# Sparse attention beside retention: values multiplied in transposed form, gate projected transposed, and a new order of scores, retention squares and first work

## The diff under test

- The attention's values: `v_att` (64 columns) is the weight and the transposed probabilities move (128 columns), where before the probabilities (128 columns) were the weight and 64 columns of values moved. The output is transposed, two heads in the two halves of the partitions.
- The attention's gate is projected transposed, so its group n holds 128 gate columns of all tokens; it is scaled by a row `half_rstd_row`, that is made with four transposes, an evacuation and a GpSimd copy. The attention's half of `mix` is then transposed already, and its 16 transposes go.
- The softmax's 1/sum is applied to the probabilities ahead of their transposes: a reciprocal on VectorE and two scalings on ScalarE for each step. The outputs of blocks 0 and 1 are copied to `qT` until the gates are there.
- The attention gate comes before the retention gate.
- In a slot TensorE does scores, retention, values and transposes of the probabilities in this order; before it was values, retention scores, transposes, scores, retention outputs. ScalarE squares the retention outputs ahead of copying the transposed probabilities and of scaling.
- Of the first work: row tile 3 is loaded after tile 2 and squared by ScalarE, not VectorE; the second half of the row norms moves behind the first rotation on GpSimd; lo·hi goes before hi·lo; a split moves behind two scalings. The rotation signals before `kz` is made.
- 3 top-k rounds per slot until slot 15 (before: 17), then 2; the reciprocal stands behind the first of them.

```diff
...
           ("ret_v", BASE + IDX_W + 2 * RH * RQK, RH * RV),
-          ("ret_gate", BASE + IDX_W + 2 * RH * RQK + RH * RV, RH * RV),
-          ("att_gate", 3 * ATT_W, ATT_W)]
+          ("att_gate", 3 * ATT_W, ATT_W),
+          ("ret_gate", BASE + IDX_W + 2 * RH * RQK + RH * RV, RH * RV)]
...
-RET0 = MT * C_RG
+RET0 = MT * C_AG
+STASHED = 2
...
-        n = min(4 if g <= 9 else 3 if g <= 17 else 2, ROUNDS * (MT - 1) - done)
+        n = min(4 if g <= 9 else 3 if g <= 15 else 2, ROUNDS * (MT - 1) - done)
...
-            load_rows(3)
...
             load_rows(2)
+            load_rows(3)
...
                 pe.wait_ge(xlo_done, k + 1)
+                for m in range(MT):
+                    pe.matmul(z_bank(m)[:, 0:IDX_W], xT_lo[:, k, m * P:(m + 1) * P], split_unit(w_hi, u)[:, kk, :],
+                              start=False, stop=False)
                 if u < BY_K and kk == 0:
                     pe.wait_ge(wlo_first[u], 1)
                 else:
                     pe.wait_ge(wlo_done, u + 1)
                 for m in range(MT):
-                    o, t = z_bank(m)[:, 0:IDX_W], slice(m * P, (m + 1) * P)
-                    pe.matmul(o, xT_hi[:, k, t], split_unit(w_lo, u)[:, kk, :], start=False, stop=False)
-                    mm = pe.matmul(o, xT_lo[:, k, t], split_unit(w_hi, u)[:, kk, :], start=False, stop=False)
+                    mm = pe.matmul(z_bank(m)[:, 0:IDX_W], xT_hi[:, k, m * P:(m + 1) * P], split_unit(w_lo, u)[:, kk, :],
+                                   start=False, stop=False)
                 return mm
...
+                    if c == C_AG:
+                        e = slice(m * P, (m + 1) * P)
+                        pe.matmul(o, hi[:, kk, e], xT_hi[:, k, :], start=first, stop=False)
+                        pe.matmul(o, lo[:, kk, e], xT_hi[:, k, :], start=False, stop=False)
+                        mm = pe.matmul(o, hi[:, kk, e], xT_lo[:, k, :], start=False, stop=last)
+                        continue
...
+            def turn_rstd():
+                pe.wait_ge(rstd_spread, 1)
+                pe.wait_ge(t_evac, 3 * MT)
+                pe.wait_ge(klo_done, MT)
+                for m in range(MT):
+                    mm = pe.transpose(mid_ps[:, m * P:(m + 1) * P], junk[:, m * P:(m + 1) * P], ident)
+                mm.then_inc(rstd_turned, 1)
...
             def values(s):
                 b, p = s // PAIRS, s % PAIRS
-                if p == 0 and b >= 1:
-                    pe.wait_ge(y_att_psum, b)
-                for hh in range(2):
-                    h = 2 * p + hh
-                    pe.wait_ge(pt_evac, 2 * s + hh + 1)
-                    for j in range(b + 1):
-                        mm = pe.matmul(att_ps[:, h * HD:(h + 1) * HD], probT[:, hh, j * P:(j + 1) * P],
-                                       v_att[:, j, h * HD:(h + 1) * HD], start=(j == 0), stop=(j == b))
+                if p == 0 and 1 <= b <= STASHED:
+                    pe.wait_ge(y_stashed, b)
+                elif p == 0 and b > STASHED:
+                    pe.wait_ge(att_mixed, b)
+                pe.wait_ge(pt_evac, 2 * s + 2)
+                for j in range(b + 1):
+                    for hh in range(2):
+                        h = 2 * p + hh
+                        mm = pe.matmul(att_ps[64 * hh:64 * hh + 64, p * P:(p + 1) * P], v_att[:, j, h * HD:(h + 1) * HD],
+                                       probT[:, hh, j * P:(j + 1) * P], start=(j == 0), stop=(j == b))
                 mm.then_inc(pv_done, 1)
...
-                    pe.wait_ge(exp_done, 2 * s + hh + 1)
+                    pe.wait_ge(p_scaled, 2 * s + hh + 1)
...
+                pe.wait_ge(kz_done, n + 1)
...
             def transpose_mix(m):
-                pe.wait_ge(att_mixed, m + 1)
                 pe.wait_ge(ret_mixed, m + 1)
                 pe.wait_ge(pt_evac, 2 * steps_before_mix(m))
-                for half in range(2):
-                    if m >= 1:
-                        pe.wait_ge(mixlo_done, 2 * (m - 1) + half + 1)
-                    for j in range(KH):
-                        e = (KH * half + j) * P
-                        mm = pe.transpose(trans_ps[half][:, j * P:(j + 1) * P], mix[:, m, e:e + P], ident)
-                    mm.then_inc(mixT_mm, 1)
+                if m >= 1:
+                    pe.wait_ge(ret_lo_done, m)
+                for j in range(KH):
+                    e = ATT_W + j * P
+                    mm = pe.transpose(trans_ps[1][:, j * P:(j + 1) * P], mix[:, m, e:e + P], ident)
+                mm.then_inc(mixT_mm, 1)
...
                 retention = RET0 <= g < RET0 + 2 * MT
-                if 0 <= g - ATT0 - 2 < STEPS:
-                    values(g - ATT0 - 2)
+                if 0 <= g - ATT0 < STEPS:
+                    scores(g - ATT0)
                 if retention and (g - RET0) % 2 == 0:
                     ret_scores((g - RET0) // 2)
-                if 0 <= g - ATT0 - 1 < STEPS:
-                    transpose_probs(g - ATT0 - 1)
-                if 0 <= g - ATT0 < STEPS:
-                    scores(g - ATT0)
                 if retention and (g - RET0) % 2:
                     n = (g - RET0) // 2
                     if n == 1:
                         pe.wait_ge(qx_done, MT)
                     ret_out(n)
+                if 0 <= g - ATT0 - 2 < STEPS:
+                    values(g - ATT0 - 2)
+                if 0 <= g - ATT0 - 1 < STEPS:
+                    transpose_probs(g - ATT0 - 1)
...
+                    if i < MT:
+                        act.wait_ge(az_done, i + 1)
+                        act.activation(th[:, :], attT[:, i, :], ACT.Tanh).then_inc(tanh_done, 1)
+                    else:
+                        act.activation(th[:, :], src[:, :], ACT.Tanh, scale=half_rstd[:, m:m + 1]).then_inc(tanh_done, 1)
...
+            def scale_probs(s):
+                b = s // PAIRS
+                act.wait_ge(rden_done, s + 1)
+                for hh in range(2):
+                    pr = prob[:, hh, 0:cols(b)]
+                    act.activation(pr, pr, ACT.Copy, scale=rden[:, s % 2, hh:hh + 1]).then_inc(p_scaled, 1)
+            def stash_y(b):
+                act.wait_ge(pv_done, PAIRS * (b + 1))
+                act.wait_ge(q_lo_done, b + 1)
+                act.activation(qT[:, :, b * P:(b + 1) * P], att_ps[:, :].rearrange("p (a t) -> p a t", a=PAIRS),
+                               ACT.Copy).then_inc(y_stashed, 1)
...
+            def att_hi(m):
+                t = slice(m * P, (m + 1) * P)
                 act.wait_ge(proj_done, GROUPS - MT + m + 1)
-                for half in range(2):
-                    act.wait_ge(mixT_mm, 2 * m + half + 1)
-                    act.activation(xT_hi[:, KH * half:KH * (half + 1), m * P:(m + 1) * P],
-                                   trans_ps[half][:, :].rearrange("p (k t) -> p k t", k=KH), ACT.Copy).then_inc(mixhi_done, 1)
+                act.wait_ge(att_mixed, m + 1)
+                act.activation(xT_hi[:, 0:KH, t], attT[:, :, t], ACT.Copy).then_inc(att_hi_done, 1)
+            def ret_hi(m):
+                act.wait_ge(proj_done, GROUPS - MT + m + 1)
+                act.wait_ge(mixT_mm, m + 1)
+                act.activation(xT_hi[:, KH:KT, m * P:(m + 1) * P], trans_ps[1][:, :].rearrange("p (k t) -> p k t", k=KH),
+                               ACT.Copy).then_inc(ret_hi_done, 1)
+            def rstd_row():
+                act.wait_ge(rstd_turned, 1)
+                act.activation(half_rstd_row[:, :], mid_ps[:, :], ACT.Copy).then_inc(rstd_row_done, 1)
...
+            square_x(3)
...
-                if 0 <= g - ATT0 - 1 < STEPS:
-                    probT_out(g - ATT0 - 1)
...
                     ret_squares((g - RET0) // 2)
+                if 0 <= g - ATT0 - 1 < STEPS:
+                    probT_out(g - ATT0 - 1)
+                if 0 <= g - ATT0 < STEPS:
+                    scale_probs(g - ATT0)
+                done = g - ATT0 - 2
+                if 0 <= done < PAIRS * STASHED and done % PAIRS == PAIRS - 1:
+                    stash_y(done // PAIRS)
+                if 0 <= g - (GROUPS - 2) < MT:
+                    att_hi(g - (GROUPS - 2))
...
-                pool.wait_ge(sq_even, pair + 1)
-                pool.wait_ge(sq_odd, pair + 1)
+                pool.wait_ge(sq_act, 2 * pair + 1)
+                pool.wait_ge(sq_dve, 1)
...
-                    if s == 1 and pair == 0:
-                        x_rstd(1)
                     here, there = (slice(ROPE_HALF * x, ROPE_HALF * (x + 1)) for x in (s, 1 - s))
                     chain(pool.tensor_tensor(ta[:, :, :, here], z[:, :, :, here], cos, ALU.mult))
                     last = chain(pool.tensor_tensor(tb[:, :, :, here], z[:, :, :, there], sin[:, :, :, here], ALU.mult))
                 pool.wait_ge(rope_step, last)
                 pool.tensor_tensor(z[:, :, :, 0:2 * ROPE_HALF], ta, tb, ALU.add).then_inc(rope_done, 2)
+                if pair == 0:
+                    x_rstd(1)
...
```

(147 more changed lines are left out.)

67 lines of the change are left out of this document (31 added, 36 removed).

## The computation

```python
u = rms_norm(h, norm_gain[layer])
z = jnp.einsum('bsd,de->bse', u, w_in[layer])
(q_a, k_a, v_a, g_a, q_i, k_i, w_i, q_r, k_r, v_r, g_r) = jnp.split(z, split_points, axis=-1)
...
y_a = dsa_attention(q_a, k_a, v_a, q_i, k_i, w_i, topk).reshape(B, S, ATT_WIDTH)   # 8 heads x 64, 128 keys per query
y_a = y_a * jax.nn.silu(g_a)
...
y_r = retention(q_r, k_r, v_r).reshape(B, S, RET_V_WIDTH)                          # 4 heads, qk 64, v 128
y_r = y_r * jax.nn.silu(g_r)
mix = jnp.concatenate([y_a, y_r], axis=-1)
h = h + jnp.einsum('bse,ed->bsd', mix, w_out[layer])
```

## Baseline

| what | value |
|---|---|
| median of 3 runs | 291.82 us (291.4 to 291.87) |
| the profiled execution: its time / its span | 291.78 us / 290.0 us |
| TensorE matmul busy | 280.5 us, 97% |
| TensorE weight loads busy (beside the matmuls) | 239.6 us, 83% |
| VectorE busy | 203.1 us, 70% |
| ScalarE busy | 142.2 us, 49% |
| GpSimd busy | 65.5 us, 23% |
| granted TensorE clock, mean | 0.996 of full |
| chain that ended last | PE 61%, DVE 22%, DMA 5%, issue 4% |
| DVE busy from 40 to 140 us | 95.7 us |
| DVE busy from 140 to 280 us | 77.9 us |

### Profiler output for the unedited kernel

How to read it: one execution, slowest core, us unless ns; L and a number is a source line. 1 busy time by engine, 2 the same in 40 slices (tenths; PEclk the granted TensorE clock), 3 DMA queues, 4 the chain that set the end, 5 groups by cost and what they waited for, 6 DMA issues and landing times.

```text
span 290.0 us, 4405 instructions
## 1 busy us (share of the span) xinstructions
PE 280.5 (97%) x1506; PEld 239.6 (83%) x1506; DVE 203.1 (70%) x418; ACT 142.2 (49%) x303; POOL 65.5 (23%) x121
## 2 busy tenths in 40 slices
PE   7999999999999999999999999999999999999992
PEld 7996778888888788887888888888888888888892
DVE  4866779999999999999946554658635634853342
ACT  5757637525545314584368442592534662351231
POOL 1026812142200068856400103012020020000111
PEclk9999999999999999999999999999999999999998
DMA  7998404211422043152204220212200407301113
GB/s 262 407 399 299 146 3 129 82 23 60 145 73 75 4 148 88 52 145 75 75 6 138 75 72 0 84 63 73 76 0 2 145 0 241 123 36 36 75 72 146
DMA packets 13989, 30.10 MB, mean 104 GB/s; under 512 B 1168, under 2 KB 1680, under 8 KB 13968
## 3 DMA queue, kind: packets, MB, share of 16 engines
q1 hardware_dynamic: 13392, 29.04, 30.0%
q10 hardware_dynamic: 576, 0.79, 0.7%
HBM read 27.73 MB, written 2.10 MB: 103 GB/s over the span
## 4 chain that ended last, share of the span: by engine, by line
PE 61%; DVE 22%; DMA 5%; issue 4%; POOL 3%; SPq 2%; ACT 1%; POOLq 0%; DVEq 0%; ACTq 0%
PE bank L445 15%; PE bank L447 14%; PE bank L446 14%; PE bank L496 6%; DVE keys L1093 6%; DVE top L1091 5%; DMA w_raw<-in_w_in 5%; DVE w_lo L989 3%; PE bank L510 3%; DVE keys L1078 2%; PE bank L526 2%; DVE k_stack L1054 2%; PE bank L525 2%; PE bank L535 1%; PE bank L556 1%
## 5 line engine op out<-in xcount | busy, mean ns | idle before, releaser
L445 PE MATMUL bank<-w_hi,xT_hi 128*128 128x512 f32 (+1 forms) x296 | 116.6, 394 | 1.2 <-DVE w_lo L989 1.2
L447 PE MATMUL bank<-w_hi,xT_lo 128*128 128x512 f32 (+1 forms) x296 | 114.1, 385 | 0.0
L446 PE MATMUL bank<-w_lo,xT_hi 128*128 128x512 f32 (+1 forms) x296 | 113.8, 385 | 0.0
L445 PEld LDWEIGHTS bank<-w_hi,xT_hi 128*128 128x128 f32 x296 | 55.7, 188 | 12.7 <-DVE w_lo L989 2.4
L447 PEld LDWEIGHTS bank<-w_hi,xT_lo 128*128 128x128 f32 x296 | 55.6, 188 | 11.5
L446 PEld LDWEIGHTS bank<-w_lo,xT_hi 128*128 128x128 f32 x296 | 55.7, 188 | 9.8
L989 DVE TENSOR_TENSOR w_lo<-w_raw,w_hi 128x1024 fp32r<-128x1024 f32 x36 | 45.2, 1275 | 16.3 <-ACT w_hi L626 16.1
L626 ACT ACTIVATE w_hi<-w_raw 128x1024 fp32r<-128x1024 f32 x36 | 37.4, 1053 | 6.7 <-PE bank L447 3.4
L744 ACT ACTIVATE work<-work,small 128x128 f32<-128x128 f32 (+3 forms) x32 | 17.7, 555 | 31.4 <-DVE small L1116 31.3
L1091 DVE MAX8 top<-keys 128x8 f32<-128x256 f32 (+2 forms) x48 | 26.9, 559 | 1.3
L926 POOL TENSOR_TENSOR th<-zt,tab 128x64 f32<-128x64 f32 (+1 forms) x24 | 12.5, 522 | 60.6 <-ACT zt L673 57.6
(11 more groups left out here) (131 smaller groups left out, 376.7 us busy)
## 6 DMA issues: line engine op xcount, KB each, us to landing
w_raw<-in_w_in SPq DMA_DIRECT2D x28, 512.0 KB, 3.7
w_raw<-in_w_out SPq DMA_DIRECT2D x8, 512.0 KB, 3.6
retT<-in_x SPq DMA_DIRECT2D x8, 256.0 KB, 3.7
x_h<-in_first SPq DMA_DIRECT2D x2, 836.0 KB, 8.0
out<-x_h SPq DMA_DIRECT2D x4, 320.0 KB, 2.4
mix<-in_first SPq DMA_DIRECT2D x3, 418.0 KB, 4.6
v_ret<-in_x SPq DMA_DIRECT2D x2, 512.0 KB, 11.7
v_att<-in_x SPq DMA_DIRECT2D x2, 512.0 KB, 10.0
```

Of the source, the lines that this page charges most:

```text
L445: pe.matmul(o, xh, hi[:, kk, c0:c0 + w], start=first, stop=False)
L446: pe.matmul(o, xh, lo[:, kk, c0:c0 + w], start=False, stop=False)
L447: mm = pe.matmul(o, xl, hi[:, kk, c0:c0 + w], start=False, stop=last)
```

## A guess before measuring

TensorE was taken to bound the kernel (busy 280.5 of 290.0 us). Savings of 5.6 us (values) and 1.2 us (transposes), together 6.8 us, less 1.5 us for weight changes and waits, gave 286.5 us, between 283.5 and 290.5.

## On the chip

New time over old: 1.020, so slower.

The change made the kernel slower: 297.47 us (297.11 to 298.35, 5 runs) against 291.69 us for the kernel before, a ratio of 1.020 (95% interval 1.018 to 1.022). The forecast was 286.5 us, faster, with a range up to 290.5.

A forecast was written before the change was run, and what follows sets the result against it.

The forecast's parts named there:

- The value instructions: TensorE's 160 value instructions in the attention: 73 instead of 107 ns each, 35 ns less, so 5.6 us go.
- The 16 transposes left against 4 added: TensorE's transposes of the mix go, those for the row of norms come: 12 x 97 ns = 1.2 us saved.
- a small loss: New short waits at the first work, counted within the 1.5 us taken off the savings.
- The step that failed: TensorE's new order of scores and transposes in a slot: counted as nothing, since the slot's products hide either order.
- A second term: On TensorE, 16 changes between wide and narrow weights and new short waits at first work and gate: 1.5 us lost, estimated.
- The rival of the forecast: Scores to transposes: TensorE waits 0.6 us in 16 attention slots, 9.6 us back, about 294.5 us; chance of slower 0.10.

## Review

### Why the prediction was wrong

**What was sized rightly.** The value instructions went from 107 to 67 ns each in groups of twelve (0.80 us), and from 105 to 74 ns in groups of eight (0.84 to 0.59 us); 73 had been forecast from the retention's product with the same 64-column weights, and 5.6 us for all 160 of them. Their weight loads fell from a median of 192 to 137 ns. That agrees with the Trainium skill, "TensorE: Matmul & The Clock Gate", section "LDWEIGHTS (loading the stationary operand)", which has the time of a load go with the number of columns, not with the rows. An estimate by its formula gives 107 ns for 128 columns and 53 ns for 64; the loads in the trace are longer and fall by less than half. The 16 transposes left against 4 added, for which 1.2 us had been forecast, and the new first work brought slot 5 forward by 1.5 us, a gain that the forecast had counted as a small loss.

**The step that failed: "The reordering of scores and transposes I count as nothing, since a slot's products hide either order."** The main cause of the 297.47 us is TensorE's new order in a slot, which puts the retention's products ahead of the transposes of the last step's probabilities. With nothing changed but the place of the transposes, moved to ahead of the retention, the same kernel takes 286.20 us; with the retention last it takes 286.86 us. The new order put alone into the kernel before costs 6.8 us (298.44 against 291.69).

**A second term was too small as well.** The forecast took off 1.5 us for changes between wide and narrow weights and for new short waits. With TensorE's order of before put back, the changed kernel takes 293.18 us, and with ScalarE's order put back too 292.71 us: 1.0 us above the kernel before, where the forecast had 5.3 us below it. In that kernel TensorE waits 8.4 us in all, against 3.9 us in the kernel before. The order of before has the retention scores ahead of the transposes too. The two orders that brought the savings out (286.20 and 286.86 us) have the transposes ahead of all retention products.

**Why an order costs so much.** The retention's products need work of VectorE that is done late in the slot: the new state, and the last multiplication of the previous chunk. At the end of the slot they found it done; moved forward they waited 2.04 us in slot 27 and 1.50 us in slot 28. Against the kernel of 286.20 us, the changed kernel loses 11.3 us: 5.7 us are waits of the retention's products, 3.3 us are waits of the transposes of `mix`, and some 1.4 us a fall of TensorE's clock behind one of these. They hang together by a buffer. The masked maximum overwrites the probabilities which the transposes read. In slot 27 it starts at 192.10 us instead of 186.73, 4.8 us later counted from the slot's start: ahead of the transposes now stand the wait of 2.0 us, the retention's products (1.9 us) and the values (0.8 us). The exponentials, the retention's squares and its last multiplication, for which the next retention product waits, all start later for it.

That the place of the transposes matters, and not the wait alone, was shown by a pair: with scores, values, retention, transposes the kernel takes 294.00 us, with scores, transposes, retention, values 286.20 us, though the retention stands nearly equally late in the slot in both (behind 0.8 us of values, or 0.65 us of transposes). The kernel before with the new order alone says the same: its retention output waited only 0.28 us in slot 27, yet the masked maximum came 2.3 us later in the slot and the retention scores of the next slot waited 1.96 us. The Trainium skill, the same page, section "Step-by-step: what each phase is for", says that TensorE may pull weight loads ahead but keeps its matmuls in program order. The trace agrees: in slot 27 the transposes' operands were ready at 183.76 us, and they started at 191.38, behind the waiting product.

**The late copy on ScalarE.** The copy of the transposed probabilities now stands behind the next exponentials and the retention squares, and the transposes of `mix` waited 1.16 and 2.13 us for it. (For the second wait the profile names no releaser; the copy ended at 241.95 us and the transposes started at 242.05.) The forecast did not look at this. Put back alone it returns 2.2 us (295.25 us). But with the transposes ahead of the retention it costs no wait although the copy is where the change put it, so it is a consequence more than a cause of its own.

**The rival of the forecast had the right sign for another reason.** It named 294.5 us, by 0.6 us of waiting in each of 16 attention slots because scores to transposes passes VectorE and ScalarE twice. TensorE's waits for scaled probabilities are 0.4 us in all, once, at 108 us, and the kernel of 286.20 us keeps the whole longer path. The longer path does have a part in the loss, but only in the orders that have retention products ahead of the transposes. In the changed kernel the new state that slot 27's retention output waits for is done 1.8 us later in the slot than before, since ScalarE's copy (0.74 us) and scalings (1.01 us) stand ahead of the work that VectorE's new state stands behind. From 120 to 140 us, the stretch that it pointed to, TensorE was busy for 20.00 of 20 us.

**What could have been read before.** The chance of 0.10 for slower was too low, since the order of one engine's queue had been moved and no row had been read for what the moved products wait for: the trace of the kernel before showed the new state done at 187.81 us, and the products that need it at 189.38 us. The reserve was 1.6 us, and the move, ahead of values and transposes that took from 186.74 to 188.61 us there, is 1.9 us. That makes a wait of 0.3 us, and 0.28 us is what the kernel before with the new order alone had there; the rest of the 2.04 us came from ScalarE's new work. So this reading gives the sign of the move and not its size: the size comes from the chains that the late transposes hold up.

**The 286.20 us are not the forecast come true.** They lie 0.3 us from the 286.5 us, but the sum is another. Of the 5.5 us gained on the kernel before, the start of slot 5 has 1.4 us, which the forecast had not counted; the slots 24 to 33 have 4.1 us; and the slots 5 to 23, six of which have the faster values, have none (they take 0.3 us longer). That the totals meet is in part luck.

**What stays open.** With both the TensorE and the ScalarE order of before, the changed kernel takes 292.71 us, some 6 us above the kernels with the transposes ahead. Its retention scores wait 1.56 us in slot 28, at a place where the kernel before did not wait: their operand comes 1.7 us later in the slot, and TensorE is ready 0.3 us earlier. By the trace the attention's gate, which VectorE now scales ahead of ScalarE's tanh, holds up ScalarE there; no run tested this. Why the slots 5 to 23 gained nothing was not looked into. What ScalarE's squares ahead of its copies and scalings bring was not measured by itself.

### What to carry to other kernels

When instructions change places in one engine's queue, price the move from the trace before: for each moved instruction, when was its last operand ready, and when did it start? A reserve smaller than the move becomes a wait. Then ask what stands behind the moved instruction in the queue and who waits for that, even where it does not wait itself. Put what other engines' chains hang on (here the transposes that free the probabilities' buffer) ahead of what waits for a late operand itself: the same products in another order were worth 11 us of 297.

### What the runs showed of the hardware

- A single wait can cost a second time through TensorE's clock. In the changed kernel, after the wait of 2.13 us that ended at 242.05 us the granted clock fell: the projection products came 425 ns apart between 243.31 and 246.29 us, where 228 ns is usual, so TensorE was at the lower of its two levels (1.2 of 2.4 GHz) for about 3 us. Seven steps of 0.2 us are some 1.4 us. TensorE's clock in the changed kernel at this place, as 4 us stretches (stretch, length, busy time of TensorE, its weight loads, VectorE, ScalarE and GpSimd, then clock, DMA share and GB/s):

```profile
240.00:244.00 4.00, 1.95 (x9) 1.69 (x10) 1.20 (x3) 4.00 (x14) 1.56 (x3) 0.89 0.00 0
244.00:248.00 4.00, 4.00 (x25) 2.89 (x24) 2.67 (x4) 1.12 (x2) 0.00 (x0) 0.69 0.12 19
```

The column after GpSimd is the clock: 0.89, then 0.69. TensorE's busy share shows 4.00 of 4 us in the second, because slower products look just as busy. The fall does not follow every such wait: after the 2.04 us in slot 27 of the same kernel the clock stayed at 1.00. It fell after a wait of 2.14 us in the kernel with the values moved ahead of the retention (0.62 from 240 to 244 us), and after one of 1.96 us in the kernel before with the new order (0.50 from 204 to 208 us).

- Weights of 64 columns with 128 moving columns went at 67 ns per instruction when the two halves alternate, against 107 ns for 128-column weights with only 64 moving: twice the moving columns, and faster. Columns and alternation were changed together, so what each brings was not separated.
